# First pooling block: seven tiles gather K in four parts, and groups of rows are turned in other places

### Which function is being tuned?

```python
hx = rmsnorm(x, norm_mix) * (1 + sc_m) + sh_m            # sc_m, sh_m: from silu(c) @ w_ada
pool, q, k, v = split(hx @ w_in)                         # 1024, 1024, 256, 256 columns
q, k = rope(rmsnorm(q)), rope(rmsnorm(k))
attn = softmax(q @ [k_ctx, k].T / sqrt(128)) @ [v_ctx, v]
pooled = centred mean over windows 2/4/8/16 - pool       # per channel group of 256
mix = concat([(pooled @ w_grp) * scale, attn]) @ w_out
x = x + g_m * mix
x = x + g_f * swiglu(rmsnorm(x) * (1 + sc_f) + sh_f)     # D_FF = 5632
out = rmsnorm(x, final_norm)                             # T = D = 2048, 256 context rows
```

### What does the change do?

The first seven tiles, not four, gather K in four parts, and their seven evictions follow together. The weight block and the last three scale chunks are loaded behind rows 4 to 7 of x, rows 4 to 7 are normalised before the first part, and the second group is turned behind the first chunk's scaling. Rows 8 to 11 are normalised behind the seven evictions; the third group is turned behind tile 7, the fourth behind tiles 10 and 11. The rope table goes from the SyncE queue to the GpSimd queue.

```diff
         wada_load(4, ascale[0], "g_a0")
-        win_load(0, 0)
-        wada_load(5, ascale[1], "g_a1")
-        wada_load(6, ascale[2], "g_a2")
...
         for k in range(4):
             x_rows(k)
-        for k in range(4, 6):
-            x_load(k)
-        wada_load(7, ascale[3], "g_a3")
-        for k in range(6, 8):
-            x_load(k)
+            x_load(k + 4)
+        win_load(0, 0)
+        for c in range(1, 4):
+            wada_load(4 + c, ascale[c], "g_a%d" % c)
         for jp in range(8):
             x_turn(0, jp)
+        for k in range(4, 8):
+            x_rows(k)
+            x_load(k + 4)
+
+
+        KT = 7
         for c in range(4):
-            if c == 3:
-                for k in (4, 5):
-                    x_rows(k)
-                    x_load(k + 4)
             for piece in wada_pieces(4 + c, ascale[c], 7):
                 piece()
...
             scale_win(wring[0], range(4 * c, 4 * c + 4))
-            for t in range(4):
+            if c == 0:
+                for jp in range(8):
+                    x_turn(1, jp)
+            for t in range(KT):
                 inproj(wring[0], t, t, range(4 * c, 4 * c + 4))
-        for k in (6, 7):
-            x_rows(k)
-            x_load(k + 4)
+        for t in range(KT):
+            u_out(0, t, t)
...
-        for t in range(16):
+        for k in range(8, 12):
+            x_rows(k)
+            x_load(k + 4)
+            if k == 11:
+                win_load(1, 1)
+        for t in range(KT, 16):
             g, tt = t // 4, t % 4
-            if g > 0:
-                if tt == 0:
-                    for c in range(4):
-                        inproj(wring[0], t, t % 4, range(4 * c, 4 * c + 4))
-                else:
-                    inproj(wring[0], t, t % 4)
+            if tt == 0:
+                for c in range(4):
+                    inproj(wring[0], t, t % 4, range(4 * c, 4 * c + 4))
+            else:
+                inproj(wring[0], t, t % 4)
             u_out(0, t, t % 4)
-            if g < 3:
-                x_turn(g + 1, 2 * tt)
-                x_turn(g + 1, 2 * tt + 1)
-            if g < 2:
-                k = 8 + t
-                x_rows(k)
-                if k + 4 < 16:
-                    x_load(k + 4)
-                if k == 9:
-                    win_load(1, 1)
-            if t == 8:
+            if t == 7:
+                for jp in range(8):
+                    x_turn(2, jp)
+            if t in (8, 9):
+                x_rows(2 * t - 4)
+                x_rows(2 * t - 3)
+            if t in (10, 11):
+                for jp in range(4):
+                    x_turn(3, 4 * (t - 10) + jp)
+            if t == 9:
                 for k in (16, 17):
                     x_load(k)
-                s.dma("sp", rope.ap, rope_d, "g_rope", writes=[rope.k()])
+                s.dma("pool", rope.ap, rope_d, "g_rope", writes=[rope.k()])
                 wada_load(0, ashift[0], "g_a3")
```

### What did one profiled run look like?

How to read it: one execution, slowest core, us unless ns; L and a number is a source line. 1 busy time by engine, 2 the same in 40 slices (tenths; PEclk the granted TensorE clock), 3 DMA queues, 4 the chain that set the end, 5 groups by cost and what they waited for, 6 DMA issues and landing times.

```text
span 2966.4 us, 40855 instructions; the slowest of 8 cores (2945.0 to 2966.4 us)
## 1 busy us (share of the span) xinstructions
PE 2778.4 (94%) x16084; PEld 1369.0 (46%) x16084; DVE 930.8 (31%) x1574; ACT 723.9 (24%) x1232; POOL 154.0 (5%) x286
## 2 busy tenths in 40 slices
PE   2699999999998999999999999698999999999995
PEld 1354446677544444444444444244444444444442
DVE  1327663222233024024115115341142033033136
ACT  2513667788425000000000003033000000000012
POOL 1001320000000000000000000000000000000000
PEclk7799999999999999999999999799999999999997
DMA  9882153565853343343443443933343343443343
GB/s 189 240 144 42 29 116 58 93 108 87 182 103 55 67 82 74 71 82 70 84 82 68 73 91 64 263 71 58 75 89 71 72 88 62 84 77 75 71 87 133
DMA packets 33020, 276.70 MB, mean 93 GB/s; under 512 B 4288, under 2 KB 4544, under 8 KB 4800
## 3 DMA queue, kind: packets, MB, share of 16 engines
q0 software_dynamic: 26784, 236.11, 42.8%
q1 hardware_dynamic: 6048, 37.98, 3.7%
HBM read 474.52 MB, written 16.78 MB: 166 GB/s over the span
## 4 chain that ended last, share of the span: by engine, by line
PE 88%; DMA 6%; another core or an unknown queue 2%; DVE 2%; ACT 1%; issue 1%; POOL 0%; DVEq 0%; SPq 0%; ACTq 0%; POOLq 0%
PE ps L887 41%; PE ps L940 20%; PE ps L421 9%; PE ps L843 5%; PE ps L703 4%; PE ps L689 4%; DMA out<-arena 2%; DMA arena<-x 2%; DMA arena<-wo 1%; PE ps L339 1%; PE ps L664 1%; DVE arena L947 1%; ACT arena L375 1%; DMA arena<-wgu 1%
## 5 line engine op out<-in xcount | busy, mean ns | idle before, releaser
L887 PE MATMUL ps<-arena 128*128 128x512 bf16 x5632 | 1223.5, 380 | 15.3 <-DMA arena<-wgu 6.7
L887 PEld LDWEIGHTS ps<-arena 128*128 128x128 bf16 x5632 | 552.1, 98 | 684.4 <-issue 24.7
L940 PE MATMUL ps<-arena 128*128 128x512 bf16 x2816 | 609.1, 379 | 0.0
L891 ACT ACTIVATE arena<-ps 128x512 f32<-128x512 f32 x176 | 105.0, 597 | 1548.7 <-PE ps L887 1548.7
L892 DVE TENSOR_TENSOR arena<-ps,arena 128x512 bf16<-128x512 f32 x176 | 121.8, 692 | 1094.7 <-PE ps L887 1086.4
L940 PEld LDWEIGHTS ps<-arena 128*128 128x128 bf16 x2816 | 275.6, 98 | 332.2
L421 PE MATMUL ps<-arena 128*128 128x512 bf16 x1312 | 307.1, 392 | 25.6 <-DVE arena L407 19.3
L823 DVE TENSOR_TENSOR arena<-ps,arena 128x512 f32<-128x512 f32 x320 | 221.3, 691 | 323.5 <-PE ps L940 232.1
L692 ACT ACTIVATE arena<-ps 128x1024 bf16<-128x1024 f32 x288 | 282.3, 1022 | 79.0 <-PE ps L689 76.0
L843 PE MATMUL ps<-arena 128*128 128x512 bf16 x1024 | 235.8, 394 | 34.0 <-DVE arena L823 28.0
L824 DVE TENSOR_TENSOR arena<-arena 128x512 f32<-128x512 f32 x320 | 221.6, 693 | 76.6 <-DMA arena<-x 42.6
(11 more groups left out here) (79 smaller groups left out, 991.0 us busy)
## 6 DMA issues: line engine op xcount, KB each, us to landing
arena<-wgu POOLq DMA_DIRECT2D x88, 1024.0 KB, 8.6
arena<-wada POOLq DMA_DIRECT2D x24, 2048.0 KB, 16.8
arena<-wd POOLq DMA_DIRECT2D x32, 1408.0 KB, 10.2
arena<-x POOLq DMA_DIRECT2D x16, 1024.0 KB, 18.9
arena<-wo POOLq DMA_DIRECT2D x16, 1024.0 KB, 8.9
arena<-x SPq DMA_DIRECT2D x16, 1024.0 KB, 9.9
out<-arena SPq DMA_DIRECT2D x16, 1024.0 KB, 6.1
arena<-win POOLq DMA_DIRECT2D x5, 2048.0 KB, 20.2
```

Source lines behind the costliest of these rows:

```text
L887: s.op("pe", [lambda e, kc=kc, g_=g_, b=b: e.matmul(bank(b), lhsT=w4[:, g_, kc, :], rhs=cat_ap(kc, *cr), start=(kc == 0), stop=(kc == 15)) ...
L891: s.op("act", lambda e: e.activation(out=sgb.ap, in_=bank(gb_), func=AF.Silu), reads=[ps(gb_)], writes=[sgb.k()])
L940: s.op("pe", [lambda e, fl=fl, t=t, w3=w3: e.matmul(bank(t), lhsT=actT.ap[:, fl, t * 128:(t + 1) * 128], rhs=w3[:, fl, :], start=(fl == 0) ...
```

### What were the times without the change?

| | |
|---|---|
| time, median of 3 | 2966.72 us (2961.3 to 2968.05) |
| profiled execution | 2968.09 us, span 2966.4 us on its slowest core |
| TensorE busy | 2778.4 us, 94% of the span |
| first 26 us: TensorE busy, DMA share | 0.00 us, 0.91 |
| 52 to 75 us: TensorE busy, DMA share | 13.31 us, 0.99 |
| 118 to 143 us: TensorE busy, DMA share | 18.30 us, 0.87 |
| 160 to 178 us: TensorE busy, DMA share | 18.00 us, 0.96 |
| 225 to 260 us: TensorE busy, DMA share | 35.00 us, 0.44 |

### Did it help?

About level: a run takes 0.27% less time than it did.

The changed kernel takes 2957.8 us (median) against 2966.59 us; the ratio is 0.9973 with a 95% interval of 0.9963 to 0.9984, so 8.0 us faster (4.7 to 11.0 us of 2966.59 us). Some executions of these kernels are slower by a lowered TensorE clock on one die and are left out of every ratio here, but not of these two medians. In the profiled execution the changed kernel took 2954.34 us.

What follows compares the result with a forecast made beforehand. DMA queues, then TensorE with pauses, bound the first 180 us. Last chunk at 98 us, then parts, pauses, turns and tiles to 165.5, plus restart: block ends near 169.5, 4.7 us earlier; 2962 us, range 2953 to 2971.

Steps and rivals of the forecast that it cites:

- The rope table: Early loads: with rope out of the early stretch, the last scale chunk lands at 98 us, not up to about 100.2 us.
- the colder restart: TensorE after the new pauses: a tile takes 5.93 against 3.48 us, costing 2 to 4 us more by the block's end.
- two new pauses: TensorE waits 7.5 us while rows 8 to 11 are normalised behind seven evictions, then 4 us for rows 12 to 15.
- The early gather: Ahead of the last scale chunk, three more tiles gather three quarters of K: 36 matmuls at 0.218 us, 7.8 us.
- The early turns: The second group is turned ahead of the last scale chunk: 6.1 us, as the first group was.
- The removed pauses of 4.5 and 5.7 us: First pooling block: the change removes pauses of 4.5 and 5.7 us in front of groups that were not ready.
- The way to a slower kernel: TensorE stays at 0.37 us a matmul, parts queue, last ends near 120: about 2971 us; slower by over 0.2%: chance 0.18.

### Why was the prediction right, and where its reasons were not?

**The main cause.** The changed kernel is 8.0 us faster (ratio 0.9973, 0.9963 to 0.9984), because TensorE pauses less in the first pooling block: the second group of rows is turned ahead of the last scale chunk, where TensorE had time, and no longer behind it, and two large loads no longer stand ahead of data that TensorE waits for (each of the two was moved alone in the kernel before). The gather of seven tiles takes part of that back. The size of each part, by the start of the second block's first shift products (the mark; 185.3 us before, 176.0 us after, 9.3 us apart; the median of the cores, one execution each):

| what was changed alone | the mark moved by |
|---|---|
| kernel before, second weight issued behind row tile 15 | -5.0 us |
| kernel before, rope table out of the first 45 us | -3.3 us |
| changed kernel with four tiles: second group turned ahead of the last chunk, against behind it | -5.2 us |
| seven tiles gathered in parts, against four | +2.7 us |

The four sum to -10.8 us, 1.5 us more than was measured. They need not add up, since two were measured in the kernel before and two in the changed one, and they are not all that changed. An estimate from the same marks has two larger parts behind the 1.5 us. The last chunk's products start 3.0 us later than before (96.5 against 93.5 us), though the rope table by itself brings them 2.6 us earlier: with all eight rows ahead of it, the chunk comes some 5.6 us later. Against this, the way from these products to the mark is 91.8 us in the kernel before, 86.0 us with the weight moved alone, and 81.8 us in the changed kernel with four tiles and the second group turned late. The last 4 us go to turns in one piece and rows normalised in other places, which remove a pause of 4.50 us. No run isolates either part.

**The forecast of 2962 us, a little faster, was right in direction, and the range of 2953 to 2971 us holds 2957.8 us.** It gave 4.7 us; 8.0 us were measured. That nothing behind the first block gives the gain back held too: the fourth shift products still start 9.2 us earlier.

**The mis-sized term was the colder restart.** The forecast added up the last parts (the last quarter of K for seven tiles), two new pauses, turns and tiles to 165.5 us for the end of the first block, and then added 2 to 4 us for slow matmuls behind the pauses. The block ended at 165.7 us, as the sum was without that term. In the trace, tile 11 behind the second pause took 4.55 us against 3.45 us, and the turns behind the first took 6.52 us, against the 6.1 us that the sum already had for them: 1.5 us together. The last parts, which began at 99.79 us and not at 102 us, took that up. That the sum without the term came out within 0.2 us is in part luck, as errors of 1 to 2 us cancelled in it.

**The two new pauses were right.** Forecast 7.5 and 4 us; measured 8.01 and 4.48 us. Their reason held too. Rows 8 to 11 are in memory near 107 us (DMA share 0.07 from 105 to 112 us), but ScalarE does its work in order and starts on them at 109.16 us, directly behind the last of the seven evictions. With these rows ahead of the evictions the pause before the turns was gone, one of 4.69 us came before tile 7, and the mark came 3.4 us earlier. The Trainium skill ("PSUM — Partial Sum Buffer", Engine vs sequencer instructions) says that the queues of ScalarE and VectorE are strict FIFO; the square at 109.16 us, with all four rows there 2 us before, agrees.

**The early gather was counted as a benefit, and by the mark it is a cost.** The forecast booked 7.8 us of matmuls as done ahead of the last chunk, and the 7.5 us pause as a separate loss. They are one thing: with four tiles, tiles 4 to 7 run for 13.8 us behind the last parts while rows 8 to 11 are normalised, and there is no pause. With seven there is only tile 7 to run in that time. Work brought forward left a hole where it had stood. On top, the turns behind that hole ran at a lower clock: 6.52 us at a granted 0.50, against 4.46 us at 1.00 with four tiles.

**The early turns were right in direction, and nearly in size.** Forecast 6.1 us for turning the second group ahead of the last chunk; measured 5.2 us. In the path, behind busy matmuls, such turns take 4.5 us, not the 6.1 us of the first group.

**The removed pauses of 4.5 and 5.7 us were listed, but their cause was not groups that were not ready.** In the kernel before, rows of a later group are normalised between the turns of a group, and the copies of these turns out of PSUM stand on VectorE behind them. The pause of 4.50 us ends with such a copy at 110.96 us, right behind a row's multiply at 109.16 us; with the turns in one piece it is gone. The pause of 5.74 us ends in the same way, behind row tile 14, and that row came late. The second block's weight was issued at 115.06 us, between row tiles 13 and 14, and row tile 14, issued at 118.45 us, landed 19.60 us later behind it. With that one load moved behind row tile 15 in the kernel before, a pause of 1.73 us was left and the mark came 5.0 us earlier. In the diff this move is a side effect of the regrouped loop, which also takes the rows from between the turns; in the changed kernel either could have removed the second pause.

**The rope table was seen, and priced at about 2 us by way of an earlier last chunk.** The forecast put the chunk at 98 us instead of 100.2 us; it came at 96.5 us. Put back into the first 45 us of the changed kernel, the table delayed the last chunk's products by 3.1 us (96.5 to 99.6 us), and the mark by 1.7 us. The Trainium skill ("DMA: Bandwidth & Descriptors", Issuing engines are not separate DMA queues) says that loads issued by different engines share the same sixteen DMA engines and interleave; a load on the SyncE queue that delays one on the GpSimd queue by 3.1 us agrees.

**The way to a slower kernel did not come, by a narrow margin.** It needed TensorE to stay at 0.37 us a matmul, so that the parts of one chunk still run when the next chunk lands. The 28 matmuls behind the third chunk took 8.62 us, 0.31 us each, and TensorE then waited only 0.65 us for the last chunk.

### What carries over to other kernels?

Work moved ahead of a wait is a gain only if what stood behind the wait was not covering another engine's work: look at what that engine does there, in its order, before booking the matmuls as saved. In a stretch where the DMA share is near 1, the order of the loads is much of the schedule: find the load that the next pause waits for, and see what was issued just ahead of it; here one load moved by two loop rounds brought 5.0 us. Look also at what an in-order engine does between a turn and its copy: a pause can come from a row that the waiting tile does not need. A diff with several parts is best priced part by part at a mark close to where it acts, since the spans of the cores in one execution of the kernel before (2945.0 to 2966.4 us) lie further apart than any one part.

### What did the runs show of the hardware?

Here a long pause cost twice, by its length and by the clock behind it. In the changed kernel TensorE was idle from 112.0 to 120.0 us; its granted clock stood at 0.96 in the first half and at 0.50 in the second, and stayed at 0.50 until 124.6 us. The same 64 transposes took 6.52 us behind the pause and 4.46 us, at a granted 1.00, in the kernel with four tiles, where no pause stands before them. The levels are those of the Trainium skill ("TensorE: Matmul & The Clock Gate", Part 1: The HAM clock gate), 1.2 GHz when idle and 2.4 GHz when busy; the rows of 0.50 and 1.00 agree.
